# One pool of PSUM banks for mixer and MLP, and the pooling steps inside the chunk phase

## What was changed

The two ranges of banks become one, and a step takes the bank or banks that the planner expects to be free first. In the mixer's stream the pooling projections (`pool`) and their maps (`pmap`) move from ahead of the projections into the chunk phase, and the steps of the gate chain (`gt0` to `gt3`) now stand between the first projections and ahead of or just behind the first convolution. The pooling weights are the fifth block of a segment and no longer the second.

```diff
--- before.py
+++ after.py
@@ -23,8 +23,8 @@
 LNK = math.log(128.0 ** -0.5)
 FRING = 3
 MRING = 2
-FBANKS = (0, 1, 2)
-MBANKS = (3, 4, 5, 6, 7)
+FBANKS = (0, 1, 2, 3, 4, 5, 6, 7)
+MBANKS = (0, 1, 2, 3, 4, 5, 6, 7)
 LEAD = 1.6
 DMA_US = 7.5
 DMA_LAT = 3.0
@@ -44,28 +44,31 @@
 
 def mixer_stream(l, s):
 
-    w = [Want("gate", l, s, 0, -1)]
-    w += [Want("o", l, s, h, -1) for h in range(4)]
-    for kind, i in (("gt0", 0), ("pool", 0), ("pool", 1), ("gt1", 0), ("pmap", 0), ("pool", 2), ("gt2", 0), ("pmap", 1),
-                    ("pool", 3), ("gt3", 0), ("pmap", 2), ("proj", 0), ("pmap", 3)):
-        w.append(Want(kind, l, s, i, -1))
+    w = []
+
+    def add(*kinds):
+        for kind, i in kinds:
+            w.append(Want(kind, l, s, i, -1))
+
+    add(("gate", 0), ("o", 0), ("o", 1), ("o", 2), ("o", 3), ("gt0", 0), ("proj", 0), ("gt1", 0), ("proj", 1), ("gt2", 0))
     for t in range(8):
-        if t + 1 < 8:
-            w.append(Want("proj", l, s, t + 1, -1))
-        w.append(Want("conv", l, s, t, -1))
-    w += [Want("ktr", l, s, 0, -1), Want("v", l, s, 0, -1), Want("s", l, s, 0, -1)]
+        if 0 < t < 7:
+            add(("proj", t + 1))
+        add(("conv", t))
+        if t == 0:
+            add(("gt3", 0))
+    add(("ktr", 0), ("v", 0), ("s", 0), ("pool", 0))
     for c in range(4):
         if c < 3:
-            w += [Want("ktr", l, s, c + 1, -1), Want("v", l, s, c + 1, -1)]
+            add(("ktr", c + 1), ("v", c + 1))
         if c:
-            w.append(Want("ht", l, s, c - 1, -1))
-        w += [Want("oo", l, s, c, -1), Want("dc", l, s, c, -1)]
+            add(("ht", c - 1))
+        add(("oo", c), ("dc", c))
         if c < 3:
-            w.append(Want("s", l, s, c + 1, -1))
-        w.append(Want("hn", l, s, c, -1))
-    w += [Want("outp", l, s, c, -1) for c in range(3)]
-    w.append(Want("ht", l, s, 3, -1))
-    w += [Want("outp", l, s, c, -1) for c in range(3, 8)]
+            add(("s", c + 1), ("pool", c + 1))
+        add(("hn", c), ("pmap", c))
+    add(("outp", 0), ("outp", 1), ("outp", 2), ("ht", 3))
+    add(*(("outp", c) for c in range(3, 8)))
     return w
 
 
@@ -195,8 +198,8 @@
     return []
 
 
-M_LAST = (("o", 3), ("pool", 3), ("proj", 3), ("proj", 7), ("v", 3), ("outp", 3), ("outp", 7))
-M_FIRST = {("o", 0): 0, ("pool", 0): 1, ("proj", 0): 2, ("proj", 4): 3, ("v", 0): 4, ("outp", 0): 5, ("outp", 4): 6}
+M_LAST = (("o", 3), ("proj", 3), ("proj", 7), ("pool", 3), ("v", 3), ("outp", 3), ("outp", 7))
+M_FIRST = {("o", 0): 0, ("proj", 0): 1, ("proj", 4): 2, ("v", 0): 3, ("pool", 0): 4, ("outp", 0): 5, ("outp", 4): 6}
 
 
 def f_last(x, segs):
@@ -232,7 +235,6 @@
     free = dict.fromkeys(("PE", "ACT", "DVE", "POOL", "SP", "DMA"), 0.0)
     bank_free = [0.0] * 8
     uses = [0] * 8
-    rot = {"f": 0, "m": 0}
     end, steps = {}, []
     landed = {"f": [12.0 + 8.0 * i for i in range(FRING)], "m": [12.0, 20.0]}
     idle = 0.0
@@ -246,8 +248,9 @@
         return t
 
     def banks_of(n, x):
-        pool, name = (FBANKS, "f") if n == "mlp" else (MBANKS, "m")
-        return name, [pool[(rot[name] + i) % len(pool)] for i in range(N_BANKS.get(x.kind, 1))]
+
+        pool = FBANKS if n == "mlp" else MBANKS
+        return sorted(pool, key=lambda bk: (bank_free[bk], bk))[:N_BANKS.get(x.kind, 1)]
 
     def start_of(n, x):
 
@@ -255,7 +258,7 @@
             t = need_time(needs(x))
             if t is None:
                 return None
-            t = max([t] + [bank_free[bk] + SEM for bk in banks_of(n, x)[1]])
+            t = max([t] + [bank_free[bk] + SEM for bk in banks_of(n, x)])
             if (x.kind, x.i) in M_FIRST:
                 wi = (x.l * 4 + x.s) * 7 + M_FIRST[(x.kind, x.i)]
                 if wi >= len(landed["m"]):
@@ -292,8 +295,7 @@
             pick = min((n for n in at if at[n] is not None), key=lambda n: at[n])
         x = streams[pick][pos[pick]]
         pos[pick] += 1
-        name, bks = banks_of(pick, x)
-        rot[name] += len(bks)
+        bks = banks_of(pick, x)
         banks = []
         for bk in bks:
             banks.append((bk, uses[bk]))
@@ -507,7 +509,7 @@
         dve_h = sem("dve_h")
         dve_ffn = sem("dve_ffn")
 
-        MI = {"o": 0, "p": 1, "q": 2, "k": 3, "v": 4, "wo0": 5, "wo1": 6}
+        MI = {"o": 0, "q": 1, "k": 2, "v": 3, "p": 4, "wo0": 5, "wo1": 6}
         MCOL = {"q": 0, "k": 512, "v": 1024, "o": 1544, "p": 2056}
 
         def gate_v(l, s, k):
@@ -541,7 +543,7 @@
         def m_tiles():
             for l in range(L):
                 for s in range(NSEG):
-                    for n in ("o", "p", "q", "k", "v"):
+                    for n in ("o", "q", "k", "v", "p"):
                         yield w_in_d[l][:, MCOL[n]:MCOL[n] + 512].rearrange("(k p) n -> p k n", p=128)
                     for i in range(2):
                         yield w_out_d[l][:, i * 512:(i + 1) * 512].rearrange("(k p) n -> p k n", p=128)
```

## The program it belongs to

```python
D_MODEL, SEQ, DEPTH = 1024, 2048, 4       # 4 mLSTM heads x 128, 4 pooling groups x 128, D_FF = 4096

def hybrid_mixer(x, w_in, b_gate, w_conv, hn_g, w_pool, pool_scale, w_out):
    u = x @ w_in                                              # q, k, v, gates, output gate o, pooling p
    qk = jax.nn.silu(causal_conv(u[..., OFF_Q:OFF_V], w_conv))
    ...
    h = mlstm_chunkwise(q, k, v, i_pre, f_pre)                # the chunk phase: state carried from chunk to chunk
    ...                                                       # layer norm of each head, times hn_g
    y_m = sigmoid(o) * h
    y_p = multiscale_pool(u[..., OFF_P:D_IN], w_pool, pool_scale)
    return jnp.concatenate([y_m, y_p], axis=-1) @ w_out

def multiscale_pool(p, w_pool, scale):
    # per group of 128 channels: trailing mean over 2/4/8/16 frames minus the token, then a 128x128 map, then the scale
    ...

def reference(x, ...):
    for l in range(DEPTH):
        mix = hybrid_mixer(x, ...)
        x = layer_norm(ALPHA * x + mix, ln1_g[l], ln1_b[l])
        x = layer_norm(ALPHA * x + jnp.square(jax.nn.relu(x @ w_ff1[l])) @ w_ff2[l], ln2_g[l], ln2_b[l])
    return x
```

## Baseline

| what | value |
|---|---|
| time, median of 3 runs | 3171.53 us (3163.88 to 3600.11) |
| the profiled execution's own time | 3161.88 us |
| its span, slowest core (3) | 3160.8 us |
| TensorE matmul busy | 2943.4 us (93%) |
| VectorE busy | 1689.5 us (53%) |
| ScalarE busy | 1052.8 us (33%) |
| GpSimd busy | 774.7 us (25%) |
| granted TensorE clock, mean of core 3 | 0.973 |
| share of TensorE in the chain that ended last | 75% |

### One profiled run, no edit

How to read it: one execution, slowest core, us unless ns; L and a number is a source line. 1 busy time by engine, 2 the same in 40 slices (tenths; PEclk the granted TensorE clock), 3 DMA queues, 4 the chain that set the end, 5 groups by cost and what they waited for, 6 DMA issues and landing times.

```text
span 3160.8 us, 48516 instructions; the slowest of 8 cores (3143.3 to 3160.8 us)
## 1 busy us (share of the span) xinstructions
PE 2943.4 (93%) x15154; PEld 1379.3 (44%) x15154; DVE 1689.5 (53%) x3994; ACT 1052.8 (33%) x1744; POOL 774.7 (25%) x1378
## 2 busy tenths in 40 slices
PE   4679899979999999999999999999999999999996
PEld 2334444434444444444444444444444444444442
DVE  1344655463546656466455655466564664557436
ACT  3332332433332333324332343423333243322110
POOL 1332142413131141312231141411314122311001
PEclk8789999989999999999999999999999999999998
DMA  9348888965656566655665665664666556645642
GB/s 202 55 71 122 127 131 127 141 114 87 94 82 100 81 94 95 95 94 88 101 94 79 98 105 82 95 94 81 94 94 94 94 87 101 94 67 98 116 75 73
DMA packets 284369, 309.46 MB, mean 98 GB/s; under 512 B 12216, under 2 KB 275032, under 8 KB 284120
## 3 DMA queue, kind: packets, MB, share of 16 engines
q0 software_dynamic: 272512, 269.04, 57.7%
q1 hardware_dynamic: 11608, 37.31, 4.0%
HBM read 566.71 MB, written 8.65 MB: 182 GB/s over the span
## 4 chain that ended last, share of the span: by engine, by line
PE 75%; DVE 9%; issue 5%; DMA 5%; ACT 3%; POOL 1%; DVEq 0%; ACTq 0%; SPq 0%; POOLq 0%
PE PS L860 24%; PE PS L869 24%; PE PS L756 10%; PE PS L843 6%; PE PS L798 4%; PE PS L786 3%; DMA MR<-w_in 3%; DVE WS L1076 2%; DVE XF L1199 1%; PE PS L852 1%; DVE LST L1184 1%; DMA LNB<-ln_b 1%; DVE XF L1202 1%; PE PS L743 1%; ACT L913 1%
## 5 line engine op out<-in xcount | busy, mean ns | idle before, releaser
L869 PE MATMUL PS<-FR,H 128*128 128x512 bf16 x4096 | 929.6, 382 | 26.2 <-DVE XF L1221 20.9
L860 PE MATMUL PS<-XB,FR 128*128 128x512 bf16 x4096 | 919.4, 380 | 8.8 <-DVE XF L1221 3.6
L869 PEld LDWEIGHTS PS<-FR,H 128*128 128x128 bf16 x4096 | 396.9, 98 | 500.0 <-issue 45.9
L860 PEld LDWEIGHTS PS<-XB,FR 128*128 128x128 bf16 x4096 | 393.5, 98 | 474.6 <-issue 23.8
L756 PE MATMUL PS<-XB,MR 128*128 128x512 bf16 x2048 | 500.3, 394 | 32.8 <-DMA MR<-w_in 29.6
L1208 DVE TENSOR_TENSOR H<-H 128x512 bf16<-128x512 bf16 x512 | 214.2, 425 | 566.9 <-ACT H L998 562.5
L998 ACT ACTIVATE H<-PS 128x512 bf16<-128x512 f32 x512 | 291.4, 596 | 391.3 <-PE PS L860 390.5
L1221 DVE TENSOR_TENSOR XF<-XF,PS 128x512 f32<-128x512 f32 x384 | 258.5, 685 | 228.3 <-PE PS L869 227.0
L756 PEld LDWEIGHTS PS<-XB,MR 128*128 128x128 bf16 x2048 | 203.6, 101 | 284.1 <-issue 71.7
L612 POOL TENSOR_SCALAR DG<-IDENTB,WCVT 128x128 bf16<-128x128 bf16 x512 | 319.1, 636 | 0.2 <-issue 0.2
L900 ACT ACTIVATE XH<-XF 128x1024 bf16<-128x1024 f32 x112 | 118.3, 1056 | 552.7 <-DVE XF L1202 552.5
(11 more groups left out here) (124 smaller groups left out, 2443.7 us busy)
## 6 DMA issues: line engine op xcount, KB each, us to landing
FR<-w_ff POOLq DMA_DIRECT2D x144, 1024.0 KB, 9.9
MR<-w_in POOLq DMA_DIRECT2D x80, 1024.0 KB, 10.0
MR<-w_out POOLq DMA_DIRECT2D x32, 1024.0 KB, 10.1
LNG<-ln_g SPq DMA_DIRECT2D x19, 512.0 KB, 7.1
LNB<-ln_b SPq DMA_DIRECT2D x19, 512.0 KB, 8.5
XF<-x SPq DMA_DIRECT2D x16, 512.0 KB, 14.9
y<-XF SPq DMA_DIRECT2D x16, 512.0 KB, 2.7
WP<-w_pool POOLq DMA_DIRECT2D x4, 128.0 KB, 7.7
```

Of the source, the lines that this page charges most:

```text
L860: ins = e.matmul(ps[:, :], lhsT=W[:, k, (j % 4) * 128:(j % 4 + 1) * 128], rhs=XB[:, k, tok], start=k == 0, stop=k == 7)
L869: ins = e.matmul(ps[:, :], lhsT=H[:, j, p:p + 128], rhs=W[:, j, :], start=j == 0, stop=j == 7)
```

## Timing with the edit

New time over old: 0.9717, so faster.

The change makes the kernel faster: the ratio to the kernel before is 0.9717, with a 95% interval of [0.9681, 0.9753], about 90 us. The time lies outside the stated range of 3115 to 3180 us.

What follows compares the result with a forecast made beforehand. TensorE was taken to bound the kernel, with at most about 217 us idle to win. The opening's net 8 us and the steady part's net 12 us made 20 us off 3168: 3148 us, range 3115 to 3180.

Steps and rivals of the forecast that it cites:

- TensorE bounds the kernel, and at most 217 us of idle time can be won: Whole kernel: TensorE is busy 2943.4 of 3160.8 us, so about 217 us idle is the limit; no work is removed.
- The opening, net 8 us: First segment's mixer, without an MLP beside it: 15 us won by the new order, less 7 us for later weights.
- 7 us for later weights: Opening: charge for pooling weights requested only when the eighth projection ends, output weights later still; measured against a 10.56 us landing.
- The waits for banks and for DF, 27 us: From 300 us on: eight banks take most of 23 us behind XF additions, pooling's distance to its map most of 8.6 us.
- the casts stay: From 300 us on: TensorE's 20.0 us of waits for the casts remain.
- The net of 12 us for the steady part: From 300 us on: 27 us won from waits for banks and DF, less 15 us charged for new waits.
- The charge of 15 us for new waits: Steady part: four pooling scans join VectorE's chunk phase, and a shared bank can be held until normalised heads are read.
- The way to the other side: Fixed bank order passes mixer delays to the MLP, 3 us in 16 segments; output weights cost the opening 10 us: about 3200 us.

## Review

### Why the prediction was wrong

The forecast was 3148 us (20 us won); the runs took 3079 and 3080 us, about 90 us won. It had the way right and the size wrong.

**The main cause, as the runs show it.** Before, the pooling scans and differences (1284 and 682 ns on VectorE) stood in VectorE's queue ahead of the additions that empty the MLP's banks, and beside the gate chain. At five places of the core that was read an addition came 8.5 us after its product, the MLP's three banks were full, and TensorE stood for 2.93 us. VectorE itself had been idle for 1.95 us just ahead of the stall, with the addition ready, as its next instruction waited for ScalarE. With most of the pooling's VectorE work left out and nothing else changed, the kernel before took about 3103 us, 68 us less; left out of the changed kernel it brought only about 10. The change takes these stalls away twice over. With the shared banks alone the kernel took 3091 us, with the moved steps alone (banks divided as before, but the first free one taken; a single time) 3089 us, with both 3080 us. The losses of TensorE fell by 86.9 us on the core that became 87.2 us shorter. The Trainium skill, "PSUM — Partial Sum Buffer", section "Engine vs sequencer instructions", calls the queues of ScalarE, VectorE and GpSimd strict FIFO. The trace agrees: the addition, ready at 1240.70 us, came at 1249.25 us, behind a scan that could not start before 1247.19 us, with VectorE idle ahead of that scan.

**TensorE bounds the kernel, and at most 217 us of idle time can be won: right, with a flaw.** The gain is all TensorE's. But part of it was never idle in the profile: half clock counts as busy, and so does what a product's modelled end covers.

**The opening, net 8 us: the number came out, by luck.** The forecast was 15 us won, by projections ahead of the third weight block and by pooling steps that fill TensorE's gaps in the chunk phase, less 7 us for later weights. The first product of the MLP in the chain does start 8.1 us earlier (209.72 and not 217.82 us). But the first segment's mixer ended 6 us later, at 174.5 and not 168.2 us. The gaps of the chunk phase were not filled: there TensorE waited 16.3 us for the normalised heads before the change and 15.2 us after it. TensorE stood 6.67 us for the late pooling weights, which is about what was charged, and 5.7 us for ScalarE's scaling of the pooling map's result ahead of the output projection. What was won came in the second segment, whose pooling map and gate chain had kept TensorE waiting 4.0 us each. At equal work, over the first 5% of the columns, TensorE lost only 4.4 us less. The runs show what the moved steps did to the opening. With the old stream and the first free bank the first mixer ended at 154 to 155 us, with the new stream at 175 to 179 us. The old stream for the first segment alone, in the changed kernel, was not tried.

**The waits for banks and for DF, 27 us: nearly right.** From 300 us on, the listed waits behind the additions to XF fell from 23.0 to 1.6 us and the wait for DF from 8.6 us to none: 30 us. That the casts stay was right as well (20.0 and 19.0 us listed).

**The net of 12 us for the steady part: the step that failed.** Core 3 won 79 us there. The sum priced two kinds of waits, took every other wait as it stood, and took the list of waits for all that TensorE loses. The other listed waits that became shorter fell by 29 us. The one ahead of the gate chain's SCR went from 7.3 us to none, that for the diagonals of the convolution from 6.4 to 0.7, those of the scores and the state, listed behind VP, from 7.4 to none. The gate chain's wait goes with shared banks in an order planned anew as well as with the moved steps; the diagonals' goes with the moved steps (1.6 us left with them alone, 5.9 with the banks alone). How much the planner's order is worth shows with the banks: with shared banks but the old order the kernel took about 3127 us (37 us won), and with the order planned anew for them 3091 us (74 us won).

**The charge of 15 us for new waits: about right in size, not in kind.** Waits of 15 us came, but 9 of them are for MLP weights (11.4 us where 2.5 stood). No product of the MLP waits in the list for a bank that the mixer holds. The pooling's work on VectorE, feared as new load in the chunk phase, costs about 10 us in the changed kernel.

**What the sum did not have at all.** The waits list counts idle time only from the modelled end of a product (380 ns after its start for one of 512 columns, where the next could start after 216), and what is lost by running at half clock is in no list. After the first 5% of the columns TensorE's losses fell by 82.5 us: 51 us of listed idle time, 15 us of running at half clock, and 16 us of stalls that the modelled ends cover (126 losses of over 0.2 us at full clock hid 21.0 us so, the 28 that were left 4.6 us). The Trainium skill, "TensorE: Matmul & The Clock Gate", section "A second HAM failure mode: psum-queue depth-cycling", tells of a kernel whose short pauses between groups as it cycles through banks make the clock swing. The traces agree that pauses for banks do it, though here a single one was enough: the granted clock was 1.00 (2.4 GHz) ahead of a bank stall of 2.93 us and 0.50 (1.2 GHz) behind it, and with the bank stalls gone there is no such stretch from 699 to 3050 us.

**The way to the other side, 3 us in each of 16 segments through banks held by the mixer and 10 us for later output weights: did not occur.** Besides weights, the changed kernel's MLP products waited only 2.1 us in all from 300 us on, and no wait for output weights is listed. Even within the old division of banks the first free bank won about 22 us over the strict turn.

### What to carry to other kernels

When a product waits for its bank, find the product that filled the bank and look at what stands ahead of the evicting instruction in its engine's queue, above all at an instruction that itself waits: an engine that is half idle can still hold up TensorE. More banks, an order planned around them, or moving the long instruction away cure the same stall, so their gains don't add (74 and 75 us alone, 90 together), and more banks without a new order may only move it to the next product that needs that queue (from 2.93 to 2.81 us). In a sum, add to the listed waits what modelled ends hide and the clock that stalls can cost, and go through the whole list of waits, as a planner that lays the whole order anew changes them all. A number that comes out for one stretch proves little: here the opening's 8 us hid a loss of 6 us in the first segment, where the first free bank with the old stream had brought a gain of 13 us.

### What the runs showed of the hardware that was not expected

- Of 85 us of VectorE's work that were left out, 68 us came back in the time, with VectorE busy for 53% of the span.
- A single stall of 2.93 us on TensorE was followed by 3.4 us of half clock, so it cost some 1.7 us more than its length (an estimate, half of 3.4 us). This was met at four of five such stalls; the fifth, at 2358.7 us, left the clock at full speed. In the kernel with shared banks and a newly planned order a bank stall of 2.17 us, listed, was followed by such a stretch too (at 829.2 us, 3.4 us at 0.50).
